# The first two k-tiles of v's weights, as f32 on SyncE's queue with a cast on two engines, instead of a casting transfer on GpSimd's

## The diff under test

The first quarter (k-tiles 0 and 1 of slab 0) is no longer loaded by GpSimd's queue. SyncE issues it as two f32 transfers of 512 KB into a new buffer `wf` (in the room of slot 4, not yet used), right behind x tile 0 and ahead of x tile 1. ScalarE casts k-tile 0 between its squares of x tiles 0 and 1, VectorE casts k-tile 1 between its eviction of tile 0 and its work on tile 1. TensorE waits for the two casts in place of the quarter. x tile 3 no longer waits for a quarter. GpSimd loads slab 4 only once both casts are done.

```diff
+    wf = alloc([128, 2, 1024], F32, [slot0 + 4 * 8192], name="wf")
...
             def slab(i):
-                if i < 2:
-                    e.wait_ge(*landed_quarter[i].at(i))
+                if i == 0:
+                    e.wait_ge(*a_cp.at("w0"))
+                    e.wait_ge(*v_cp.at("w1"))
+                if i == 1:
+                    e.wait_ge(*landed_quarter.at(1))
                 e.wait_ge(*landed_slab[i % NSLOT].at(i))
...
             def v_part(t, kq):
-                if kq % 2 == 0:
-                    e.wait_ge(*landed_quarter[kq // 2].at(kq // 2))
+                if kq == 0:
+                    e.wait_ge(*a_cp.at("w0"))
+                    e.wait_ge(*v_cp.at("w1"))
+                elif kq == 2:
+                    e.wait_ge(*landed_quarter.at(1))
                 else:
                     e.wait_ge(*landed_slab[kq // 2].at(kq // 2))
...
# ScalarE
-            for t in range(5):
+            sq_in(1, 0, xs0[0][:, :])
+            e.wait_ge(*landed_k[0].at(0))
+            e.activation(out=slotk(0)[:, 0, :], in_=wf[:, 0, :], func=AF.Copy).then_inc(*a_cp.up("w0"))
+            sq_in(1, 1, xs0[1][:, :])
+            for t in range(2, 5):
                 sq_in(1, t, xs0[t % 8][:, :])
...
# VectorE
             ev(1, 0)
+            e.wait_ge(*landed_k[1].at(1))
+            e.tensor_copy(out=slotk(0)[:, 1, :], in_=wf[:, 1, :]).then_inc(*v_cp.up("w1"))
             in1(1, 1)
             hb1(1)
...
# GpSimd
                 if i < 2:
-                    e.dma_start(out=dst[:, 0:2, :], in_=src[:, 0:2, :]).then_inc(*landed_quarter[i].up(i, 16))
+                    if i == 1:
+                        e.dma_start(out=dst[:, 0:2, :], in_=src[:, 0:2, :]).then_inc(*landed_quarter.up(1, 16))
                     e.dma_start(out=dst[:, 2:4, :], in_=src[:, 2:4, :]).then_inc(*landed_slab[i].up(i, 16))
                     return
...
+            e.wait_ge(*a_cp.at("w0"))
+            e.wait_ge(*v_cp.at("w1"))
             bring(4)
...
# SyncE
             for t in range(8):
-                if t == 3:
-                    e.wait_ge(*landed_quarter[0].at(0))
                 if t == 4:
                     e.wait_ge(*landed_slab[0].at(0))
                 if t == 5:
-                    e.wait_ge(*landed_quarter[1].at(1))
+                    e.wait_ge(*landed_quarter.at(1))
                 if t == 7:
                     e.wait_ge(*landed_slab[1].at(1))
                 load_x(1, t)
+                if t == 0:
+                    for kc in range(2):
+                        e.dma_start(out=wf[:, kc, :], in_=sg_w_in[0, 128 * kc:128 * kc + 128, 2048:3072]).then_inc(
+                            *landed_k[kc].up(kc, 16))
```

More of the change, by code:

```diff
@@ L269, in build_program @@
         landed_slab = [sig("landed_slab%d" % i) for i in range(NSLOT)]
-        landed_quarter = [sig("landed_quarter%d" % i) for i in range(2)]
-        landed_g = sig("landed_g")
+        landed_quarter = sig("landed_quarter")
+        landed_g, landed_k = sig("landed_g"), [sig("landed_k%d" % i) for i in range(2)]
         landed_rows, landed_ws, landed_bs, landed_w0 = sig("rows"), sig("ws"), sig("bs"), sig("w0")
```

## The program it belongs to

```python
def trunk(x, ...):
    for i in range(DEPTH):
        h = rms_norm(x, norm_g[i, 0])
        if i % N_MIXERS == 0:
            m, vr = spatial_gate_mixer(h, sg_w_in[j], ...)
...
def spatial_gate_mixer(x, w_in, ln_g, ln_b, w_s, b_s, w_out):
    z = jax.nn.gelu(x @ w_in, approximate=False)   # x (B, L, 1024), w_in (1024, 4096)
    u, v = jnp.split(z, 2, axis=-1)                # (B, L, 2048) each
    v = layer_norm(v, ln_g, ln_b)
...
```

## Where the time went without the edit

| what | value |
|---|---|
| time, median of 3 runs | 1663.66 us (1662.73 to 1663.96) |
| the profiled execution's own time | 1664.55 us |
| its span, slowest core | 1662.9 us (cores 1659.0 to 1662.9) |
| TensorE busy | 1626.6 us, 98% |
| VectorE, ScalarE, GpSimd busy | 691.2, 529.0, 238.0 us |
| chain that ended last | PE 89%, DVE 3%, ACT 2%, DMA 1% |

### Profiler output for the unedited kernel

One profiled execution on the slowest core, in us unless ns is written; L12 is line 12 of the kernel. 1 busy time (PEld: TensorE's weight loads), 2 busy tenths in 40 slices (PEclk: granted clock), 3 DMA queues, 4 the chain that ended last, 5 costly groups with the idle time before them and its releaser, 6 DMA issues.

```text
span 1662.9 us, 29485 instructions; the slowest of 8 cores (1659.0 to 1662.9 us)
## 1 busy us (share of the span) xinstructions
PE 1626.6 (98%) x10060; PEld 893.9 (54%) x10060; DVE 691.2 (42%) x1245; ACT 529.0 (32%) x986; POOL 238.0 (14%) x352
## 2 busy tenths in 40 slices
PE   8999999999999999999999999998999999999998
PEld 5544665444655555544446556565555555555443
DVE  4787654454222222134434666666632222222222
ACT  4433333444111111133335555555431111111111
POOL 2223100111000000111112232233300000000000
PEclk9999999999999999999999999999999999999999
DMA  9885773346602321543295334338944211301232
GB/s 228 148 107 81 92 124 65 128 150 137 86 12 39 51 27 25 62 121 112 102 169 128 100 103 115 102 107 177 174 118 64 39 23 30 51 13 64 103 115 101
DMA packets 93872, 157.77 MB, mean 95 GB/s; under 512 B 7618, under 2 KB 62180, under 8 KB 93732
## 3 DMA queue, kind: packets, MB, share of 16 engines
q0 software_dynamic: 48736, 55.94, 24.9%
q1 hardware_dynamic: 44848, 99.89, 19.3%
q10 hardware_dynamic: 148, 0.05, 0.0%
HBM read 168.09 MB, written 43.71 MB: 127 GB/s over the span
## 4 chain that ended last, share of the span: by engine, by line
PE 89%; DVE 3%; ACT 2%; issue 2%; DMA 1%; POOL 1%; DVEq 0%; ACTq 0%; POOLq 0%
PE ps L562 19%; PE ps L567 18%; PE ps L503 11%; PE ps L509 11%; PE ps L463 7%; PE ps L689 6%; PE ps L369 6%; PE ps L675 3%; PE ps L331 2%; DMA slotk<-sg_w_in 1%; PE ps L613 1%; DVE ps L1247 1%; ACT hb L942 1%; PE ps L469 1%; PE ps L707 1%
## 5 line engine op out<-in xcount | busy, mean ns | idle before, releaser
L562 PE MATMUL ps<-hT,slot 128*128 128x512 bf16 (+2 forms) x1760 | 343.0, 338 | 0.9 <-DVE hT L1247 0.7
L567 PE MATMUL ps<-hT,slot 128*128 128x512 bf16 (+2 forms) x1760 | 343.0, 338 | 0.0
L1247 DVE TENSOR_TENSOR gh<-gh,ps 128x512 bf16<-128x512 bf16 (+2 forms) x220 | 128.4, 584 | 462.5 <-PE ps L567 457.8
L1040 ACT ACTIVATE gh<-ps 128x512 bf16<-128x512 f32 (+2 forms) x220 | 113.0, 514 | 474.2 <-PE ps L562 474.2
L567 PEld LDWEIGHTS ps<-hT,slot 128*128 128x128 bf16 x1760 | 172.2, 98 | 134.9
L562 PEld LDWEIGHTS ps<-hT,slot 128*128 128x128 bf16 x1760 | 171.7, 98 | 134.6 <-issue 2.0
L1754 POOL TENSOR_TENSOR stat<-stat,mhalf 128x1 f32<-128x1 f32 (+1 forms) x170 | 104.5, 620 | 695.7 <-DVE stat L1259 321.0
L503 PE MATMUL ps<-slotk,gh 128*128 128x512 bf16 x638 | 142.5, 379 | 0.0
L509 PE MATMUL ps<-slotk,gh 128*128 128x512 bf16 x638 | 142.4, 379 | 0.0
L942 ACT ACTIVATE hb<-ps 128x1024 bf16<-128x1024 f32 x60 | 61.1, 1018 | 198.9 <-PE ps L509 198.8
L463 PE MATMUL ps<-hT,slot 128*128 128x512 bf16 (+2 forms) x640 | 123.1, 338 | 1.2 <-DVE vg L1391 1.2
(11 more groups left out here) (233 smaller groups left out, 1650.4 us busy)
## 6 DMA issues: line engine op xcount, KB each, us to landing
xb<-xr SPq DMA_DIRECT2D x47, 512.0 KB, 4.0
xr<-xb SPq DMA_DIRECT2D x42, 512.0 KB, 3.2
slot<-ffn_w POOLq DMA_DIRECT2D x20, 1024.0 KB, 15.7
slotk<-ffn_w POOLq DMA_DIRECT2D x10, 1024.0 KB, 13.0
Sch<-st_in SPq DMA_DIRECT2D x16, 512.0 KB, 6.0
sts<-Sch SPq DMA_DIRECT2D x16, 512.0 KB, 3.8
xb<-xp SPq DMA_DIRECT2D x15, 512.0 KB, 4.3
yp<-xb SPq DMA_DIRECT2D x15, 512.0 KB, 2.6
```

What stands on the lines that cost most here:

```text
L562: x = e.matmul(ps(b, n), slot(base + 2 * jj)[:, kc, fs], hT[:, kc, c0:c0 + n], start=kc == 0, stop=kc == 7)
L567: x = e.matmul(ps(b, n), slot(base + 2 * jj + 1)[:, kc, fs], hT[:, kc, c0:c0 + n], start=kc == 0, stop=kc == 7)
L1040: e.activation(out=gh[:, f, c0:c0 + n], in_=ps(bank["fa", li, f, c], n), func=AF.Silu).then_inc(*a_silu.up(("f", li, f, c)))
L1247: return e.tensor_tensor(out=out, in0=a, in1=b, op=op)
```

## A guess before measuring

TensorE bounds the kernel nearly everywhere, but transfers on full DMA engines bound its first 28 us. x1's 2.9 us delay, partly taken back, leaves a net loss of about 0.5 us: 1664.2 us, between 1661.2 and 1667.0.

## Timing with the edit

The kernel needs nearly the same time, 0.15% more.

The change made the kernel slightly slower: median 1666.82 us of 20 runs against 1664.07 us of 20 runs of the kernel before, ratio 1.0015 with a 95% interval of 1.0008 to 1.0022. By the ratio that is about 2.5 us. In some executions the cores of one die run at a lower granted clock and the time is longer; the ratio here, and the medians and ratios of the experiments, leave those out (without them the medians here are 1666.71 and 1663.96 us).

What follows compares the result with a forecast made beforehand.

Steps and rivals of the forecast that it cites:

- the engines are full, and the route of the bytes doesn't matter: First 28 us: DMA engines full; a quarter costs 3.6 us on the software queue, 3.5 as f32 on the hardware queue.
- x1's delay: x1, fourth piece on the hardware queue, comes near 15.6 us; tile 1's transposes move from 15.88 to about 18.8 us.
- the weights half a microsecond sooner: First matmuls: the moved weights, with a cast of under 1 us, serve them near 13.3 us instead of 13.91.
- the last quarter 1 to 3 us sooner: Software queue: the last quarter, which releases TensorE at 27.78 us, has one less ahead and comes 1 to 3 us earlier.
- what follows x1's delay: After tile 1's transposes: some of 2.9 us is taken back, by no hold for the last quarter and sooner x tiles 4 to 6.

## Review

### Why the prediction was right

The prediction was 1664.2 us, between 1661.2 and 1667.0: a net loss of about 0.5 us, with 0.78 for "same". The measured time is 1666.82 us, ratio 1.0015: the way that was forecast and inside the range, but near its upper end, and the loss is 2.5 us, five times the forecast. Part of that is luck: at tile 3 the loss was 3.6 us, which kept to the end would have given about 1667.7 us, outside the range, and why 0.9 us of it was gone at the end is not known.

**The main cause of the outcome.** x tile 1 stands behind 1 MB of f32 weights on its queue while a second queue shares full DMA engines, so its squares on ScalarE, the first step of its norm, start at 17.0 us instead of 8.9 (slowest core of each profile), TensorE idles 3.9 us for its transposes, and its clock then falls to 1.2 GHz. At the first whole unit of tile 3 the kernel is 3.6 us behind, average of the cores. Placing x1 fourth in the kernel before, with no other weights path, loses 2.2 us there and takes 1666.30 us, ratio 1.0011 (1.0002 to 1.0021), though a weight quarter that came 2.0 us later has a part in it. Keeping the change whole but starting GpSimd's weights 4.6 to 6 us later brings tile 1's transposes back to 15.6 us, as before, and takes 1664.20 us, ratio 1.0001 (0.9992 to 1.0011), so f32 transfers and casts as such cost nothing that the time resolves. Of the 3.6 us at tile 3, 1.3 remain there, behind a new wait of 1.7 to 2.9 us for GpSimd's later weights; that this wait is all of it isn't shown. With 512 KB instead of 1 MB ahead of x1, the loss at tile 3 is 0.9 us and the ratio 0.9998 (0.9988 to 1.0008).

**Right: the engines are full, and the route of the bytes doesn't matter.** The step said that moving a quarter from the casting queue to the f32 queue saves almost no transfer time. The two queues held 90.6% of the engines in the first 28 us before and 90.3% after.

**Right: x1's delay.** It was put at 15.6 us for the landing and 18.8 for the transposes. Measured: squares at 14.8 to 17.1 us, 16.2 on average; transposes at 17.9 to 20.2, 19.3 on average.

**Right: the weights half a microsecond sooner.** Their first matmuls were put at 13.3 us instead of 13.91, 0.6 sooner; on the average of the cores they start at 13.1 instead of 13.7. (The slowest cores of the two profiles, two different ones, show 14.29 and 13.91.) It holds on this queue only: with the same transfers on ScalarE's queue, a third beside two busy ones, the weights were there at 20.8 us on the slowest core, against 13.1 beside one. The Trainium skill, "DMA: Bandwidth & Descriptors", section "Queues, rings and completion order", states that each engine takes turns between the queues that have work for it, a packet at a time. The two times agree with it.

**Wrong: the last quarter 1 to 3 us sooner.** It has one quarter less ahead of it in its queue, but the weights that left took the engines from the other: the hardware queue moved 4.46 MB in the first 28 us instead of 3.33. The issue of x7, which the last quarter releases, ends at 27.72 us against 27.92 before on the slowest cores, and at 27.4 against 27.7 on average. So next to nothing was gained at the place that set the pace.

**The term that was mis-sized: what follows x1's delay.** The prediction let a delay of 2.9 us shrink to 0.5, so it counted on 2.4 us being taken back behind it. The delay went from 3.7 us at tile 1's transposes only to 3.6 at tile 3's unit. Two things were left out. First, TensorE had less waiting there to give back: between the two points it idled 1.6 us before, on average, and 0.1 after. Second, its clock: behind the long wait the granted clock averaged 0.50 to 0.68 over 20 to 24 us on seven of eight cores, where it was 1.00 before, and TensorE's busy time between the two points grew from 13.6 to 15.0 us, so that the loss rose to 4.8 us at tile 2's transposes in between. With 44 more identity products in the wait, which kept the clock up on six of eight cores, tile 3's unit began 1.0 us sooner. That the time moved with it (1665.33 against 1666.71 us) is not shown beyond the intervals.

**Open.** Between tile 3's start and the end the average core gained back 0.9 us. One profiled execution of each kernel can't tell whether that is the change or chance.

### What to carry to other kernels

Where the DMA engines are full, as here (90.6% before, 90.3% after), moving a transfer to another queue bought no engine time; it decided what came first. So put the tile that starts the longest chain at the head of its queue and let the bulk start later. Ask of each moved transfer what now stands behind it, and which engines, working in program order, will hold that work up while they wait for it. Before counting on a delay being taken back, read how long TensorE idles behind it (1.6 us here): at the same clock no more than that can come back there. When a wait grows on TensorE, add the time after it at 1.2 GHz to the wait itself.

### What was not expected of the hardware

With GpSimd's weights held back until 7.5 us, SyncE's queue was nearly alone before that, with ScalarE's small loads beside it. Its windows on the slowest core (columns as above, DMA share and GB/s last):

```profile
4.00:8.00 4.00, 3.84 (x39) 3.60 (x36) 0.46 (x2) 2.52 (x4) 0.96 (x2) 1.00 0.98 199
8.00:12.00 4.00, 2.84 (x48) 2.70 (x48) 2.27 (x4) 1.06 (x1) 2.03 (x3) 1.00 0.98 322
```

The engines were 0.98 busy in both stretches and moved 199 GB/s in the first and 322 in the second. In the first stretch the kernels before and after, with GpSimd's weights under way too, moved 217 and 209. So busy engines are no measure of bytes, and the low rate of the first stretch may be one reason why x1 came later than expected there, which no run tests. The runs don't show what held the first 8 us back.
